# Softmax scaling and two evictions moved to ScalarE, and conv taps interleaved, in the mixers of a two-layer trunk

## What was changed

The softmax scaling goes from two wide VectorE operations to eight ScalarE activations a group, placed behind the first gate's sigmoids; VectorE keeps the reciprocal. The additions of the v bias to the attention output and the copies of v go to ScalarE. The taps of both channel tiles are done alternately, taps 0 to 14 in the first place and 15 to 30 in the second, each waiting for the operation two back.

```diff
@@ ScalarE
+            def probs_scaled(l, grp):
+                act.wait_ge(S_["dve_rs"], l * PER["dve_rs"] + grp + 1)
+                for h in range(4):
+                    for o, (a, b) in enumerate(((0, P), (P, 384))):
+                        act.activation(probs[:, h, a:b], probs[:, h, a:b], ACT.Copy,
+                                       scale=att_rs[:, o, h:h + 1]).then_inc(S_["act_p"], 1)
+            def attention_out(l, grp):
+                for q in range(2):
+                    act.wait_ge(S_["pe_att"], l * PER["pe_att"] + 2 * grp + q + 1)
...
+                        act.activation(attT[r, j], halves(q)[r, o], ACT.Identity,
+                                       bias=cols[r, l, QK + 8 + j:QK + 9 + j]).then_inc(S_["act_att"], 1)
...
+                used(split_at[l] + U_V + 1)
+                for a in range(TT):
+                    act.activation(v_sb[:, a], bank[a][:, :], ACT.Copy).then_inc(S_["act_v"], 1)
...
                 exps(l, 0)
-                gate_sigmoids(l, 0, 4)
+                gate_sigmoids(l, 0, 1)
+                probs_scaled(l, 0)
+                gate_sigmoids(l, 1, 4)
                 probs_out(l, 0)
                 gate_sigmoids(l, 4, 6)
+                attention_out(l, 0)
                 mats(l, 1)
                 high_until(split_at[l] + U_G + 8)
                 exps(l, 1)
-                gate_sigmoids(l, 6, 10)
+                gate_sigmoids(l, 6, 7)
+                probs_scaled(l, 1)
+                gate_sigmoids(l, 7, 10)
                 probs_out(l, 1)
                 gate_sigmoids(l, 10, 12)
+                attention_out(l, 1)
@@ VectorE
-                step(dve.reciprocal(att_rs[:], att_sum[:]))
-                for o, (a, b) in enumerate(((0, P), (P, 384))):
-                    step(dve.tensor_tensor(probs[:, :, a:b], probs[:, :, a:b],
-                                           att_rs[:, o].rearrange("p (h o) -> p h o", o=1).to_broadcast([P, 4, b - a]),
-                                           ALU.mult), S_["dve_p"])
+                if grp:
+                    dve.wait_ge(S_["act_p"], l * PER["act_p"] + 8)
+                step(dve.reciprocal(att_rs[:], att_sum[:]), S_["dve_rs"])
...
-            def conv_taps(l, a):
-
-                w = lambda k: cols[:, l, CWC + 2 * k + a:CWC + 2 * k + a + 1]
-                step(dve.tensor_scalar(conv_acc[:, a], conv_in[:, a, 0:T], w(0), cols[:, l, CB + a:CB + a + 1],
-                                       ALU.mult, ALU.add))
-                first_low = split_at[l] + U_G + (3, 9)[a]
-                for k in range(1, CK):
-                    if k % 7 == 0:
-                        low_until(min(first_low + k // 7, split_at[l] + U_O - 1))
-                    step(dve.scalar_tensor_tensor(conv_acc[:, a], conv_in[:, a, k:k + T], w(k), conv_acc[:, a],
-                                                  ALU.mult, ALU.add), S_["dve_conv"] if k == CK - 1 else g["dve_order"])
+            def conv_taps(l, part):
+
+                first, last = ((0, 15), (15, CK))[part]
+                next_low = split_at[l] + U_G + (3, 9)[part]
+                for k in range(first, last):
+                    if k in (7, 22):
+                        low_until(min(next_low + 1, split_at[l] + U_O - 1))
+                    if k in (14, 29):
+                        low_until(min(next_low + 2, split_at[l] + U_O - 1))
+                    for a in range(2):
+                        w = cols[:, l, CWC + 2 * k + a:CWC + 2 * k + a + 1]
+                        if k == 0:
+                            dve.tensor_scalar(conv_acc[:, a], conv_in[:, a, 0:T], w, cols[:, l, CB + a:CB + a + 1],
+                                              ALU.mult, ALU.add).then_inc(S_["dve_conv"], 1)
+                        else:
+
+                            dve.wait_ge(S_["dve_conv"], l * PER["dve_conv"] + 2 * k + a - 1)
+                            dve.scalar_tensor_tensor(conv_acc[:, a], conv_in[:, a, k:k + T], w, conv_acc[:, a],
+                                                     ALU.mult, ALU.add).then_inc(S_["dve_conv"], 1)
...
-                for a in range(TT):
-                    step(dve.tensor_copy(v_sb[:, a], bank[a][:, :]), S_["dve_v"])
...
                 conv_taps(l, 0)
-                attention_out(l, 0)
```

More of the change, by code:

```diff
@@ L220, in hybrid_trunk @@
                  "act_e_out pe_combined split_hi split_lo unit_used")
-        PER = dict(pe_f=1, act_qk=12, dve_v=2, dve_fz=2, act_f=2, dve_f=9, dve_u=2, act_cg=2, dve_cv=2,
+        PER = dict(pe_f=1, act_qk=12, act_v=2, dve_fz=2, act_f=2, dve_f=9, dve_u=2, act_cg=2, dve_cv=2,
                    pool_mats=8, pe_mats=8, act_mats=8, pool_phase=2, pe_bu=4, dve_bu=4, dve_scan=4, pool_back=4,
                    pe_y=2, dve_z=2, act_gelu=1, pe_glu=2, act_glu=1, dve_glu=1, act_gate=24,
-                   pe_s=8, dve_max=2, act_exp=16, dve_p=4, pe_pt=8, act_pt=8, pe_att=4, dve_att=8,
-                   dve_conv=2, pe_ln=2, dve_ln=4, act_ln=1, act_conv=2, pe_out=12, dve_merge=4,
+                   pe_s=8, dve_max=2, act_exp=16, dve_rs=2, act_p=16, pe_pt=8, act_pt=8, pe_att=4, act_att=8,
+                   dve_conv=62, pe_ln=2, dve_ln=4, act_ln=1, act_conv=2, pe_out=12, dve_merge=4,
                    act_merged=4, dve_merged=4, dve_wo=4,
@@ L620, in exps @@
                                    accum_out=att_sum[:, 1, h:h + 1]).then_inc(S_["act_exp"], 1)
+            def probs_scaled(l, grp):
[7 more added lines that the diff above has]
+                    act.wait_ge(S_["pe_att"], l * PER["pe_att"] + 2 * grp + q + 1)
+                    for o in range(2):
+                        r = slice(64 * o, 64 * o + 64)
+                        j = 2 * grp + q
+                        act.activation(attT[r, j], halves(q)[r, o], ACT.Identity,
+                                       bias=cols[r, l, QK + 8 + j:QK + 9 + j]).then_inc(S_["act_att"], 1)
             def probs_out(l, grp):
@@ L1020, in _ @@
                 conv_taps(l, 1)
-                attention_out(l, 1)
+                dve.wait_ge(S_["dve_conv"], (l + 1) * PER["dve_conv"])
                 for a in range(2):
@@ L1285, in mats @@
                 if half == 0:
-                    pe.wait_ge(S_["dve_v"], l * PER["dve_v"] + 2)
+                    pe.wait_ge(S_["act_v"], l * PER["act_v"] + 2)
                     pe.wait_ge(S_["dve_u"], l * PER["dve_u"] + 2)
                 else:
-                    pe.wait_ge(S_["dve_att"], l * PER["dve_att"] + 4)
+                    pe.wait_ge(S_["act_att"], l * PER["act_att"] + 4)
                     pe.wait_ge(S_["act_pt"], l * PER["act_pt"] + 4)
@@ L1336, in probs_transposed @@
             def probs_transposed(l, grp):
-                pe.wait_ge(S_["dve_p"], l * PER["dve_p"] + 2 * grp + 2)
+                pe.wait_ge(S_["act_p"], l * PER["act_p"] + 8 * grp + 8)
                 for h in range(4):
@@ L1411, in _ @@
                 pe.wait_ge(S_["act_gate"], l * PER["act_gate"] + 24)
-                pe.wait_ge(S_["dve_conv"], l * PER["dve_conv"] + 2)
+                pe.wait_ge(S_["dve_conv"], (l + 1) * PER["dve_conv"])
                 product(halves(6)[:, 0], lambda k: mean_mat[:], lambda k: conv_acc[:, k], 2).then_inc(S_["pe_ln"], 1)
@@ L1425, in _ @@
                     ins.then_inc(S_["pe_glu"], 1)
-                pe.wait_ge(S_["dve_att"], l * PER["dve_att"] + 8)
+                pe.wait_ge(S_["act_att"], l * PER["act_att"] + 8)
                 pe.wait_ge(S_["act_pt"], l * PER["act_pt"] + 8)
```

## What the kernel has to compute

```python
h = rmsnorm(x, g_mix[l])
proj = h @ w_in[l] + b_in[l]
q, k, v, fz, u, cz, gz = jnp.split(proj, SPLITS, axis=-1)
att = fox_attention(q, k, v, log_sigmoid(fz))    # 8 heads of 64, causal softmax, bias F[t] - F[s]
ssm = s5_ssm(u, ...)                             # complex diagonal scan, gelu, GLU
conv = conformer_conv(cz, ...)                   # GLU, depthwise conv of 31 taps, LayerNorm, silu
gates = sigmoid(gz).reshape(B, L, 3, D)
merged = (gates[:, :, 0] * (att @ w_att_out[l]) + gates[:, :, 1] * (ssm @ w_ssm_out[l])
          + gates[:, :, 2] * (conv @ w_conv_out[l]))
x = x + merged @ w_o[l]
```

## Baseline

| | |
|---|---|
| time, median of 3 | 1827.37 us |
| the profiled execution, its span | 1824.8 us |
| TensorE busy | 1677.5 us (92%) |
| VectorE busy | 1374.6 us (75%) |
| ScalarE busy | 1045.2 us (57%) |
| GpSimd busy | 244.2 us (13%) |
| chain that ended last | TensorE 73%, VectorE 11%, GpSimd 7%, ScalarE 4%, issue 4% |

### Its profile

One profiled execution on the slowest core, in us unless ns is written; L12 is line 12 of the kernel. 1 busy time (PEld: TensorE's weight loads), 2 busy tenths in 40 slices (PEclk: granted clock), 3 DMA queues, 4 the chain that ended last, 5 costly groups with the idle time before them and its releaser, 6 DMA issues.

```text
span 1824.8 us, 24043 instructions
## 1 busy us (share of the span) xinstructions
PE 1677.5 (92%) x9072; PEld 1449.9 (79%) x9072; DVE 1374.6 (75%) x1188; ACT 1045.2 (57%) x897; POOL 244.2 (13%) x314
## 2 busy tenths in 40 slices
PE   6978898999899769699999999999999999999996
PEld 6967787999799768578788788788787787787884
DVE  6596865454458696588888789789789788788885
ACT  6442234433454133377677677677677676776774
POOL 2957300000264730000000000000000000000000
PEclk9989899999899889899999999999999999999998
DMA  7432243555353224589989899799799799799892
GB/s 202 139 116 70 83 151 128 187 189 186 130 177 124 70 81 140 200 296 373 332 319 383 291 366 373 273 376 371 276 376 370 281 371 360 272 374 342 318 382 85
DMA packets 236370, 453.25 MB, mean 248 GB/s; under 512 B 12827, under 2 KB 86843, under 8 KB 236299
## 3 DMA queue, kind: packets, MB, share of 16 engines
q1 hardware_dynamic: 235557, 451.51, 69.5%
q0 software_dynamic: 464, 0.69, 0.2%
q10 hardware_dynamic: 277, 0.08, 0.0%
HBM read 451.20 MB, written 1.05 MB: 248 GB/s over the span
## 4 chain that ended last, share of the span: by engine, by line
PE 73%; DVE 11%; POOL 7%; ACT 4%; issue 4%; DMA 1%; SPq 0%; ACTq 0%; DVEq 0%; POOLq 0%
PE bank L1248 22%; PE bank L1250 21%; PE bank L1249 21%; PE bank L1244 6%; PE bank L1568 2%; ACT unit_hi L726 2%; DVE conv_acc L961 1%; DVE arena L916 1%; PE bank L1522 1%; DVE raw_lo L811 1%; DVE unit_lo L1086 1%; POOL arena L489 1%; POOL arena L493 1%; DVE probs L939 1%; POOL arena L491 1%
## 5 line engine op out<-in xcount | busy, mean ns | idle before, releaser
L1086 DVE TENSOR_TENSOR unit_lo<-arena,unit_hi 128x2048 fp32r<-128x2048 f32 x336 | 765.5, 2290 | 143.8 <-ACT unit_hi L726 143.0
L726 ACT ACTIVATE unit_hi<-arena 128x2048 fp32r<-128x2048 f32 x336 | 643.1, 1919 | 217.2 <-PE bank L1250 217.2
L1248 PE MATMUL bank<-unit_hi,picked_hi 128*128 128x512 f32 x896 | 357.3, 399 | 7.5 <-DVE unit_lo L1086 5.2
L1250 PE MATMUL bank<-unit_hi,picked_lo 128*128 128x512 f32 x896 | 349.5, 390 | 0.0
L1249 PE MATMUL bank<-unit_lo,picked_hi 128*128 128x512 f32 x896 | 349.0, 390 | 0.0
L1248 PE MATMUL bank<-hT_hi,raw_hi 128*128 128x256 f32 x960 | 283.9, 296 | 59.2 <-DVE raw_lo L811 36.0
L1249 PE MATMUL bank<-hT_lo,raw_hi 128*128 128x256 f32 x960 | 280.4, 292 | 0.0
L1250 PE MATMUL bank<-hT_hi,raw_lo 128*128 128x256 f32 x960 | 279.9, 292 | 0.0
L811 DVE TENSOR_TENSOR raw_lo<-arena,raw_hi 128x2048 fp32r<-128x2048 f32 x83 | 191.7, 2314 | 102.7 <-ACT raw_hi L557 101.5
L1248 PEld LDWEIGHTS bank<-hT_hi,raw_hi 128*128 128x128 f32 x960 | 193.5, 202 | 63.4 <-issue 38.9
L1248 PEld LDWEIGHTS bank<-unit_hi,picked_hi 128*128 128x128 f32 x896 | 168.3, 188 | 45.4 <-DVE unit_lo L1086 8.1
(11 more groups left out here) (303 smaller groups left out, 1857.3 us busy)
## 6 DMA issues: line engine op xcount, KB each, us to landing
arena<-in_moe_w_gate SPq DMA_DIRECT2D x112, 1024.0 KB, 6.6
arena<-in_moe_w_up SPq DMA_DIRECT2D x112, 1024.0 KB, 6.9
arena<-in_moe_w_down SPq DMA_DIRECT2D x112, 1024.0 KB, 6.3
arena<-in_w_in SPq DMA_DIRECT2D x42, 1024.0 KB, 4.9
arena<-in_ffn_w_gate SPq DMA_DIRECT2D x11, 1024.0 KB, 5.1
arena<-in_ffn_w_up SPq DMA_DIRECT2D x11, 1024.0 KB, 5.1
arena<-in_ffn_w_down SPq DMA_DIRECT2D x11, 1024.0 KB, 4.9
arena<-in_w_o SPq DMA_DIRECT2D x8, 1024.0 KB, 4.9
```

The costliest lines, as they stand in the source:

```text
L726: act.activation(unit_hi[:, q], unit_raw[:, r], ACT.Copy).then_inc(g["split_hi"], 1)
L1086: dve.tensor_tensor(unit_lo[:, q], unit_raw[:, r], unit_hi[:, q].bitcast(F32), ALU.subtract).then_inc(g["split_lo"], 1)
L1248: pe.matmul(o, lhs_hi, rhs_hi, start=first, stop=False)
L1250: return pe.matmul(o, lhs_lo, rhs_hi, start=False, stop=last)
```

## Expected

Each mixer was taken as a latency chain: what counts is when VectorE's subtraction comes, not how busy VectorE is. Terms of 2.2 + 4.8 - 3.6 + 4.5 + 0.4 gave 8.3 us a layer, about +16 us: 1843.5 us, range 1831 to 1852.

## Timing with the edit

The edit cost 0.74% of the run time.

The changed kernel took 1840.76 us (median of 4 runs, 1840.11 to 1840.86) against 1827.76 us before: a ratio of 1.0074, 95% interval 1.006 to 1.0088. It is slower by 13.0 us.

What follows compares the result with a forecast made beforehand.

Steps and rivals of the forecast that it cites:

- sum of 8.3 us a layer: Whole mixer, each layer: 2.2 + 4.8 - 3.6 + 4.5 + 0.4 us slower; two layers about +16 us.
- one gain: First half of the mixer: units 6 and 7 no longer hold up GpSimd between taps, -3.6 us.
- four costs: Per mixer: unit 9 +2.2 us, taps to unit 11 +4.8, units 6 and 7 +4.5, first scaling +0.4.
- 2.2 us in the second half of a mixer: Eight scalings, put at 2.4 us, precede unit 9's high copy; its subtraction comes at 186.8 instead of 184.54.
- 0.4 in the first: First scaling group in the mixer's first half: about 0.4 us cost by the same ScalarE order.
- strongest way to a faster kernel: Paired taps at 0.28 us, unslowed by GpSimd: 28 take about 8 us, kernel 1822 us; faster given 0.08.
- -3.6 us: First half: units 6 and 7 leave the taps, where they stretched GpSimd's 0.46 us operation to 2.25.
- +4.5 us: Units 6 and 7 return after the third rotation, ahead of the second maximum, costing 4.5 us.
- +4.8 us: Second group of taps: unit 11 after 28 operations instead of 14, stretch 17.6 us instead of 12.8.

Runs made afterwards that it cites:

- taps alone: The kernel before with only the new conv_taps and its semaphore counts; scaling, attention and v evictions stay on VectorE: 1834.88 us, ratio 1.0043.

## Review

### Why the prediction was right, and where its terms were off

The forecast was 1843.5 us, slower by 16 us; measured were 1840.76 us, slower by 13.0 us, inside the range of 1831 to 1852. Direction and mechanism held. The sum of 8.3 us a layer came out near the 7.7 us measured in part by luck: one gain was 3.1 us larger than forecast, and four costs were together 2.5 us larger.

**The main cause, shown.** VectorE makes the low part of each weight unit by a subtraction, and TensorE waits for it. The subtractions among the taps stayed tied to the tap number k, while each k became two operations. Unit 11, which TensorE's last gate waits for (16.2 us instead of 8.2), slipped from behind 14 to behind 28 operations, and units 6 and 7 slipped out of the first group of taps to a place ahead of the second maximum of the softmax, where the path goes through them. With the subtractions put back by operation count and nothing else changed, the kernel took 1826.71 us (ratio to before 1.0001, interval 0.9991 to 1.001): the whole loss gone. With unit 11 alone put back behind 14 operations it took 1830.86 us, so that one subtraction is 9.3 of the 13 us. By the residual addition that ends the second mixer it is 12.0 of 13.5 us; nearly 3 of these 12 are lost again at the entry to the expert layer, where TensorE's clock rises later. Units 6 and 7 cost little on balance: the two kernels differ by 1.5 us at that addition. Such shares of two repairs do not add up, as both shorten the same path.

**The second cost, shown.** ScalarE makes the high part of each unit by a copy, without which VectorE cannot subtract. The prediction held that eight scalings ahead of that copy would cost 2.2 us in the second half of a mixer and 0.4 in the first. They took 2.87 us and not the estimated 2.4, so the costs were 2.5 and 0.8 us. With scaling and evictions on ScalarE and the taps as before, the kernel took 1832.81 us (ratio 1.0039). With the high copy ahead of the scalings, all else as changed, it took 1831.93 us, 8 us less than the changed kernel (by the ratios 1.003 and 1.0074). The length of the scalings was not the reason: they took 2.87 us there too, only nobody on the path waited for them.

**Where the gain went.** The 3.92 us of scaling taken off VectorE turned into a wait of 6.58 us for ScalarE's copy. The other gain is real and was partly seen: interleaved taps that wait for the operation two back start every 0.40 us instead of 0.52 (forecast 0.41). The forecast's strongest way to a faster kernel needed 0.28 us a tap and a GpSimd that no longer slows them; the first six taps still took 1.4 us each beside it. With each tap waiting for the one directly before it, all else as changed, the kernel took 1852.02 us, 12 us more than the changed kernel. The gain pays for the ScalarE part when the subtractions stand in their old places (1826.71 against 1832.81 us with the old taps), so the change repaired in that one point comes out even, not faster. Both repairs together, old places and the high copy first, were not run.

**The terms that missed.** "-3.6 us" for GpSimd's phase tables, which the third rotation of the scan waits for, was 6.7 us. The forecast counted only the two subtractions of 1.8 us each that no longer hold GpSimd up; it missed that GpSimd's short operations go at the pace of the taps beside them. With each tap waiting for the one directly before it that stretch was 2.7 us longer, which accounts for nearly all of the missing 3.1 us. "+4.5 us" for units 6 and 7 was 5.5: together they took 5.58 us instead of about 4.5, as GpSimd's back rotation ran beside them. "+4.8 us" for the taps was 5.6 us in layer 0 and 4.6 us in layer 1 (17.26 against 12.64 us); in layer 0 GpSimd still prepares the next layer during the taps, and those beside its 128x128 operations start 0.54 us apart instead of 0.40. The scalings were the other two, 2.5 for 2.2 us and 0.8 for 0.4. The sum of 8.3 us a layer was 7.7 at unit 11 in layer 0; the last gate ran in 8.3 instead of 8.7 us, and 7.2 and 6.3 us were left at the ends of the two mixers.

**Contention, and the place of the wait.** A subtraction holds up a GpSimd operation: in the trace before, one of 0.45 us took 2.25 us beside a subtraction of 2.29. It goes both ways: in the changed kernel two GpSimd operations of 1.3 us took 3.32 and 3.21 us beside the subtractions of units 6 and 7, which took 5.58 us instead of about 4.5. The Trainium skill, page "SBUF — State Buffer", section "Who interferes with whom", says that a VectorE instruction with two inputs in SBUF contends with a GpSimd instruction that reads SBUF, through an exclusive lock. The traces agree for taps and subtractions, both of which read two such inputs: the taps beside GpSimd's wide operations take 1.4 us instead of 0.5, one to each.
The Trainium skill, page "VectorE: DVE Perf Modes", section "The DRAIN you can't avoid", says that eight copies with a semaphore after each took as long as eight with one after the last, so that the semaphore cost nothing extra there. Here the place of the wait did cost: the same taps in the same order started every 0.52 us with a wait on the one before and every 0.40 us with a wait on the one two back.

### What to carry to other kernels

When a loop is unrolled, split or interleaved, whatever was placed by its index moves with it: recount the foreign work inside it in operations, and look which of it another engine waits for. Before an operation is moved to a less busy engine, look what stands behind it in that engine's list; here 2.9 us of idle engine time were taken in front of the one copy that the path was waiting for, and one line of order in each group would have kept them off it.
For operations like these taps (128x256, 0.5 us), a dependent chain on VectorE gains from a second independent chain only if the wait reaches back past the neighbour, and that gain can show on another engine as well.

### What the runs showed of the hardware

- GpSimd keeps step with VectorE. Its short operations (128x8) started every 0.52 us beside taps at 0.52 and every 0.40 us beside taps at 0.40; while VectorE was idle, every 0.28 us. Beside GpSimd's wide ones (128x512, 1.3 us) it is VectorE that keeps step: six taps of 1.4 us, interleaved or not.
- The same instructions at the entry to the experts cost 35.2 to 35.3 us in five kernels (before 746.32 to 781.59, changed 759.86 to 795.16, ScalarE part alone, subtractions placed by count, and the wait one back) and 38.0 to 38.2 us in three (taps alone, unit 11 early, high copy first). The granted clock of TensorE tells them apart. By stretches of the changed kernel, then of the one with unit 11 early (columns: stretch, its length, busy time and instructions of TensorE, its weight loads, VectorE, ScalarE and GpSimd, the granted clock, DMA share and GB/s):

```profile
783.50:788.50 5.00, 4.11 (x23) 4.11 (x24) 3.55 (x6) 0.00 (x0) 0.00 (x0) 0.59 0.78 229
788.50:793.50 5.00, 2.65 (x18) 2.24 (x17) 3.81 (x5) 2.54 (x3) 0.00 (x0) 1.00 0.46 188
793.50:798.50 5.00, 5.00 (x24) 4.12 (x23) 1.95 (x2) 2.48 (x2) 0.00 (x0) 1.00 0.56 206
```

```profile
771.50:776.50 5.00, 4.16 (x19) 4.16 (x20) 3.33 (x6) 0.00 (x0) 0.00 (x0) 0.50 0.78 233
776.50:781.50 5.00, 2.65 (x16) 2.46 (x15) 2.71 (x5) 2.34 (x3) 0.00 (x0) 0.82 0.45 178
781.50:786.50 5.00, 5.00 (x16) 3.98 (x17) 1.83 (x1) 0.71 (x2) 0.00 (x0) 0.66 0.38 110
```

  Both come from a stretch at 1.2 GHz (0.50). After the same work the clock goes to 2.4 GHz (1.00) and stays there in one kernel; in the other it rises later and drops again. So 3 us can come or go behind a change that has nothing to do with that place. What sets which of the two a kernel gets was not tested. The Trainium skill, page "TensorE: Matmul & The Clock Gate", Part 1, says that the clock is gated to one of two levels by how busy TensorE has been; the rows agree with the two levels.
